# Top-k passes and tie rankings redistributed between the LRU and the split of k, with v, k and q split sooner

### What does this kernel compute?

```python
u = hn @ w_in                                   # hn: normed, modulated x
xa, za, q, k, v, zb, iq, ik, iw = jnp.split(u, IN_OFFSETS, axis=-1)
# group A
xa_c, conv_new = causal_conv(xa, conv_buf, conv_w, conv_b)
h, h_last = rg_lru(xa_c, h0, w_r, b_r, w_i, b_i, lru_lambda, reset_first)
ya = rms_norm(h.astype(dt), g_a) * jax.nn.silu(za)
# group B
...
s = jnp.einsum('bthd,bsd->bths', iq, ik_all)
score = jnp.einsum('bths,bth->bts', jax.nn.relu(s), iw)
score = jnp.where(adm[None], score, neg)        # adm: block-causal, chunks of 64
_, idx = lax.top_k(score, topk)                 # 256 keys a query (144 for the sample)
...
logits = jnp.einsum('bthgd,btkhd->bthgk', qg, kg) * (HEAD_DIM ** -0.5)
p = jax.nn.softmax(logits, axis=-1)
o = jnp.einsum('bthgk,btkhd->bthgd', p, vg)
yb = rms_norm(ob.astype(dt), g_b) * jax.nn.silu(zb)
y = jnp.concatenate([ya, yb], axis=-1) @ w_out
x_out = x + gate[:, None] * y                   # then a final rms_norm
```

### Which lines change?

The tie rankings get an order of their own (tiles 2, 8, 7, 6, 3, 4, 5). 17 bit passes stand before the LRU and 17 parts in its slots: the other 14 bit passes, the closing step of the search, and the rankings of tiles 2 and 8. Behind the LRU come the rankings of 7 and 6, then VectorE's half of the k split, then 3 and 4, the root-mean-square, and 5. The rankings use three pairs of scratch tiles, so that they overlap neither what the LRU uses nor k. v is split after z_b block 2 (before: 3), k after block 4 (before: 5), and the sums of squares of the LRU are turned after block 5 (before: 4). q_raw and q_hi lie behind k_raw, so the first q load waits for the turned cached keys in place of the k split. The third turned tile of the probabilities (pt_hi_last) waits for the store of z_b block 6 alone; the wait for all z_b stores moves to the first square of the attention output.

```diff
+RANK_TILES = (2, 8, 7, 6, 3, 4, 5)
+EARLY_RANKS = 2
+RANKS_BEFORE_K = 4
 PICK_PARTS = TOP_BIT + 2 + len(PICK_TILES)
-BITS_BEFORE_LRU = 16
-PARTS_IN_SLOT = [0, 1, 0, 1] + [1] * 12
+BITS_BEFORE_LRU = 17
+PARTS_IN_SLOT = [3, 1, 1, 1] + [1] * 11 + [0]
...
+    early_rank = at("early_rank", [P, 640], F32, z.end)
+    early_eq = at("early_eq", [P, 640], BF16, z.end + nbytes([P, 640], F32))
     kv_rows = z.take("kv_rows", [P, 2, NT, P], F32)
...
+    late_rank = at("late_rank", [P, 768], F32, zone_scores + 4 * score_at(6))
+    late_eq = at("late_eq", [P, 768], BF16, zone_scores + 4 * score_at(7))
...
-    q_raw = z.take("q_raw", [P, GROUP, P], F32)
     pt_lo = [z.take(f"pt_lo_{n}", [P, 512], F32R) for n in range(PT_TILES)]
-    q_hi = z.take("q_hi", [P, NH, P], F32R)
     q_lo = z.take("q_lo", [P, NH, P], F32R)
     inv_rows = z.take("inv_rows", [P, 512], F32)
+    z = Zone(zone_kv + nbytes([P, NKV, NKEY], F32))
+    q_raw = z.take("q_raw", [P, GROUP, P], F32)
+    q_hi = z.take("q_hi", [P, NH, P], F32R)
...
     def load_values():      # on SyncE
+                sp.wait_ge(bias_done, EARLY_RANKS)
...
     def load_q(p_):         # on SyncE; now issued behind store_zb(4)
                 if p_ == 0:
-                    sp.wait_ge(k_lo_done, 1)
-                    sp.wait_ge(k_lo_dve, 1)
+                    sp.wait_ge(ck_t, 2)
...
             for m in range(1, 4):
                 load_w(J_ZB + 4 + m, ZB + (4 + m) * P)
                 store_zb(m)
-            load_keys()
-            for m in range(4, 6):
-                store_zb(m)
+                if m == 2:
+                    load_keys()
+            store_zb(4)
+            load_q(0)
+            store_zb(5)
...
     # GpSimd, per z_b block m
                 scale_zb(m)
-                if J_ZB + 3 + m < J_END:
-                    split_w(J_ZB + 3 + m, (J_ZB + 3 + m) % 2)
-                if m == 3:
+                if m == 2:
                     pool.wait_ge(v_hi_done, 2)
                     pool.tensor_tensor(v_lo[:, 0:12, :], ...)
...
+                if J_ZB + 3 + m < J_END:
+                    split_w(J_ZB + 3 + m, (J_ZB + 3 + m) % 2)
-                if m == 5:
+                if m == 4:
                     pool.wait_ge(k_hi_done, 1)
                     pool.tensor_tensor(k_lo[:, 0, :], ...)
                 if m == 6:
+                    pool.wait_ge(k_lo_done, 1)
+                    pool.wait_ge(k_lo_dve, 1)
                     split_q(0)
...
     # ScalarE, per z_b block m
-                if m == 3:
+                if m == 2:
                     act.wait_ge(v_in, 48)
                     nc.scalar.activation(v_hi[:, 0:12, :], ...)
...
-                if m == 5:      # copies of the turned cached keys, then k_hi
+                if m == 4:
...
-                if m == 4:      # ssq, lasts_t
+                if m == 5:
...
+                    root(2)
                 if m == 6:
                     split_q(0)
-                    root(2)
...
     def square_out(p_):
+                if p_ == 0:
+                    for s in range(2):
+                        act.wait_ge(staged[s], 16 * 9)
...
                     if n == PT_TILES - 1:
-                        for s in range(2):
-                            act.wait_ge(staged[s], 16 * 9)
+                        act.wait_ge(staged[(J_ZB + 6) % 2], 16 * 9)
...
     # TensorE: the turns of the cached keys go before z_b block 5,
     # the sums of squares and the last states behind it
+            pe.wait_ge(ck_in, 16)
+            for g in range(NKV):
+                if g == 1:
+                    pe.wait_ge(gate_read, 1)
+                ...
+            project(J_ZB + 5, S_ZB + 5, (J_ZB + 5) % 2)
             pe.wait_ge(hsq_step, 17)
+            pe.wait_ge(ck_read, 2)
...
     # VectorE, behind the LRU
-            for n in range(BITS_BEFORE_LRU + sum(PARTS_IN_SLOT), PICK_PARTS):
+            k_after = TOP_BIT + 2 + RANKS_BEFORE_K
+            for n in range(BITS_BEFORE_LRU + sum(PARTS_IN_SLOT), k_after):
                 pick_part(n)
-            dve.wait_ge(bias_done, len(PICK_TILES))
+            dve.wait_ge(bias_done, RANKS_BEFORE_K)
             dve.wait_ge(k_hi_done, 1)
             V.tensor_tensor(k_lo[:, 1, :], k_raw[:, 1, :], f32(k_hi[:, 1, :]), ALU.subtract).then_inc(k_lo_dve, 1)
+            for n in range(k_after, PICK_PARTS - 1):
+                pick_part(n)
             dve.wait_ge(ssa_read, 2)
             inv_rms(2, ssq[:, 1, :], rstd[:, 1, :])
+            pick_part(PICK_PARTS - 1)
+            dve.wait_ge(bias_done, len(PICK_TILES))
```

More of the change, by code:

```diff
@@ L756, in load_values, with load_q @@
                     "l b (s p) g d -> p (l b s) (g d)", p=P)).then_inc(ck_in, 16)
+            def load_q(p_):
+                i, g = PASSES[p_]
+                t0, rows_ = tile_at(i)
+                if p_ == 0:
+                    sp.wait_ge(ck_t, 2)
+                    for s in range(2):
+                        sp.wait_ge(staged[s], 16 * 4)
+                if p_ >= 1:
+                    sp.wait_ge(q_lo_done, p_)
+                heads = slice(GROUP * g, GROUP * (g + 1))
+                sp.dma_start(q_raw[:, :, 0:rows_],
+                             q_s[heads, :, t0:t0 + rows_].rearrange("h p t -> p h t")).then_inc(q_in[g], 16)
             load_w(J_ZB + 4, ZB + 4 * P)
@@ L817, in load_y @@
                 sp.dma_start(y_raw[:, e % 2, :, 0:rows_], y_s[half, :, :, t0:t0 + rows_].rearrange("k p t -> p k t")).then_inc(y_in[e % 2], 16)
-            load_q(0)
             store_zb(6)
@@ L1358, in _ @@
                     nc.scalar.activation(k_hi[:, :, :], k_raw[:, :, :], ACT.Copy).then_inc(k_hi_done, 1)
+                if m == 5:
+                    act.wait_ge(ssa_ready, 1)
+                    nc.scalar.activation(ssq[:, 1, 0:8], ps[:, 6, 0:16:2], ACT.Copy).then_inc(ssa_read, 1)
+                    nc.scalar.activation(ssq[0:T_SAMPLE, 1, 8:9], ps[0:T_SAMPLE, 6, 16:17], ACT.Copy).then_inc(ssa_read, 1)
+                    act.wait_ge(lasts_ready, 1)
+                    nc.scalar.activation(lasts_t[:, :], ps[0:64, 7, 0:P], ACT.Copy).then_inc(lasts_read, 1)
+                    root(2)
                 if m == 6:
                     split_q(0)
-                    root(2)
             slot = (J_ZB + 7) % 2
@@ L1677, in _ @@
                     project(i * 2 + (J_ZB + m), i * 2 + (S_ZB + m), (J_ZB + m) % 2)
+            pe.wait_ge(ck_in, 16)
+            for g in range(NKV):
+                if g == 1:
+                    pe.wait_ge(gate_read, 1)
+                for t in range(4):
+                    x = nc.tensor.transpose(ps[:, 6 + g, P * t:P * (t + 1)], cache_k_rows[:, t, P * g:P * (g + 1)], ident[:, :])
+                x.then_inc(ck_t, 1)
+            project(J_ZB + 5, S_ZB + 5, (J_ZB + 5) % 2)
             pe.wait_ge(hsq_step, 17)
+            pe.wait_ge(ck_read, 2)
             for i in range(NT):
@@ L1685, in _ @@
             pe.wait_ge(lru, 57)
-            pe.wait_ge(gate_read, 1)
             nc.tensor.transpose(ps[0:64, 7, 0:P], lasts[:, :, :].rearrange("p v b -> p (v b)"), ident[:, :]).then_inc(lasts_ready, 1)
[L1688 to L1695, removed]
             project(J_ZB + 6, S_ZB + 6, (J_ZB + 6) % 2)
@@ L1751, in _ @@
                 if c == 1:
-                    pe.wait_ge(ck_read, 2)
+                    pe.wait_ge(ssa_read, 2)
+                    pe.wait_ge(lasts_read, 1)
                     pe.wait_ge(k_lo_done, 1)
@@ L2126, in rank_ties @@
                 out = bias[0:r, bias_at(i):bias_at(i) + n]
-                eq, rank = tie_eq[0:r, 0:n], tie_rank[0:r, 0:n]
+                place = RANK_TILES.index(i)
+                if place < EARLY_RANKS:
+                    eq, rank = early_eq, early_rank
+                elif place < RANKS_BEFORE_K:
+                    eq, rank = tie_eq, tie_rank
+                else:
+                    eq, rank = late_eq, late_rank
+                eq, rank = eq[0:r, 0:n], rank[0:r, 0:n]
+                if place < EARLY_RANKS:
+                    for q in range(2):
+                        dve.wait_ge(kv_out[q], 64)
                 choose(V.tensor_scalar(x, x, cell(sign, i), None, ALU.mult))
@@ L2148, in pick_part @@
                 else:
-                    rank_ties(PICK_TILES[n - TOP_BIT - 2])
+                    rank_ties(RANK_TILES[n - TOP_BIT - 2])
             for n in range(BITS_BEFORE_LRU):
```

### Where does the old version spend its time?

The page is one execution under the profiler, slowest core; times in us unless marked ns, Lnnn a source line. Parts: engine busy times, 40 slices in busy tenths (PEclk is TensorE's granted clock), DMA queues, the critical chain, the costliest instruction groups (busy, mean ns, idle before and its releaser), DMA issues.

```text
span 1089.5 us, 15866 instructions
## 1 busy us (share of the span) xinstructions
PE 1004.8 (92%) x5658; PEld 901.9 (83%) x5658; DVE 755.4 (69%) x1687; ACT 511.1 (47%) x857; POOL 386.3 (35%) x247
## 2 busy tenths in 40 slices
PE   5989999999999999999999956988898789999995
PEld 3678999999989999999999955677776578888773
DVE  1677888999972669999989993666666426543345
ACT  4435666112224777777763116667776425111110
POOL 0223567211112455555566722343322323222120
PEclk9989999999999999999999988999999989999998
DMA  9612001322351222222235303244323327332221
GB/s 300 207 43 70 20 2 60 101 80 81 101 142 47 78 66 67 68 75 83 83 99 181 99 28 110 69 111 105 92 76 97 78 58 241 94 100 87 78 68 58
DMA packets 128283, 100.79 MB, mean 93 GB/s; under 512 B 12176, under 2 KB 119200, under 8 KB 128224
## 3 DMA queue, kind: packets, MB, share of 16 engines
q1 hardware_dynamic: 128224, 100.04, 31.1%
HBM read 74.04 MB, written 25.99 MB: 92 GB/s over the span
## 4 chain that ended last, share of the span: by engine, by line
PE 74%; DVE 11%; ACT 5%; issue 4%; DMA 2%; SPq 1%; POOL 1%; DVEq 0%; ACTq 0%
PE ps L589 22%; PE ps L590 21%; PE ps L591 21%; PE ps L1774 2%; DMA q_raw<-q_scratch 2%; PE ps L1504 2%; PE ps L1598 2%; DVE tie_rank L2133 2%; PE ps L1599 1%; PE ps L1489 1%; DVE bias L2064 1%; PE ps L1667 1%; DVE bias L2138 1%; DVE pt_lo L2273 1%; DVE tie_eq L2136 1%
## 5 line engine op out<-in xcount | busy, mean ns | idle before, releaser
L589 PE MATMUL ps<-h_hi,w_hi 128*128 128x364 f32 (+1 forms) x984 | 325.5, 331 | 4.8 <-DVE h_lo L1960 4.1
L590 PE MATMUL ps<-h_lo,w_hi 128*128 128x364 f32 (+1 forms) x984 | 324.4, 330 | 0.0
L591 PE MATMUL ps<-h_hi,w_lo 128*128 128x364 f32 (+1 forms) x984 | 324.1, 329 | 0.0
L2064 DVE TENSOR_SCALAR_CACHE_REDUCE bias<-scores,thr,pick 128x1024 bf16<-128x1024 f32 (+6 forms) x217 | 210.0, 968 | 0.0
L908 POOL TENSOR_TENSOR w_lo<-w_raw,w_hi 128x1024 fp32r<-128x1024 f32 (+1 forms) x41 | 100.1, 2443 | 297.5 <-ACT w_hi L1102 227.5
L589 PEld LDWEIGHTS ps<-h_hi,w_hi 128*128 128x128 f32 (+1 forms) x984 | 184.6, 188 | 7.1 <-issue 4.2
L590 PEld LDWEIGHTS ps<-h_lo,w_hi 128*128 128x128 f32 (+1 forms) x984 | 184.8, 188 | 2.0
L591 PEld LDWEIGHTS ps<-h_hi,w_lo 128*128 128x128 f32 (+1 forms) x984 | 184.6, 188 | 0.7
L1021 POOL TENSOR_TENSOR y_lo<-y_raw,y_hi 128x1024 fp32r<-128x1024 f32 (+1 forms) x18 | 41.7, 2319 | 125.6 <-ACT y_hi L1383 125.6
L1117 ACT ACTIVATE stage<-ps 128x364 f32<-128x364 f32 (+1 forms) x54 | 24.4, 473 | 113.6 <-PE ps L591 113.5
L1102 ACT ACTIVATE w_hi<-w_raw 128x1024 fp32r<-128x1024 f32 (+1 forms) x41 | 43.2, 1054 | 54.7 <-PE ps L591 52.5
(11 more groups left out here) (261 smaller groups left out, 2088.6 us busy)
## 6 DMA issues: line engine op xcount, KB each, us to landing
w_raw<-in_w_in SPq DMA_DIRECT2D x40, 512.0 KB, 4.6
w_mod_raw<-in_w_mod SPq DMA_DIRECT2D x8, 1024.0 KB, 12.6
y_raw<-y_scratch SPq DMA_DIRECT2D x16, 512.0 KB, 4.4
wo_raw<-in_w_out SPq DMA_DIRECT2D x10, 512.0 KB, 4.9
q_scratch<-stage SPq DMA_DIRECT2D x8, 546.0 KB, 3.6
y_scratch<-y_a SPq DMA_DIRECT2D x8, 546.0 KB, 3.6
zb_scratch<-stage SPq DMA_DIRECT2D x8, 546.0 KB, 3.8
x_in<-in_x_prompt SPq DMA_DIRECT2D x8, 512.0 KB, 8.1
```

The lines of the kernel that those rows point to most:

```text
L589: nc.tensor.matmul(out, w_part_hi, x_hi, start=first, stop=False)
L590: nc.tensor.matmul(out, w_part_hi, x_lo, start=False, stop=False)
L591: return nc.tensor.matmul(out, w_part_lo, x_hi, start=False, stop=last)
L2064: counted[i] = choose(V.tensor_scalar(bias[0:r, bias_at(i):bias_at(i) + n], tile_scores(i), limit, start, op, ALU.add, accum_out=cell(coun ...
```

### How fast was the old version?

| what | number |
|---|---|
| median of 3 runs | 1088.55 us |
| the profiled execution | 1091.28 us, span 1089.5 us |
| TensorE (PE) busy | 1004.8 us, 92% of the span |
| VectorE (DVE) busy | 755.4 us, 69% |
| ScalarE (ACT), GpSimd (POOL) busy | 511.1 us, 386.3 us |
| one tile of one bit pass (line 2064, VectorE) | 217 of them, mean 968 ns |
| mean granted TensorE clock | 0.975 of full speed |

### What happened to the run time?

Change in run time: -1.4%.

The changed kernel took 1072.66 us, the median of 4 runs (1070.13 to 1075.49), beside 1088.38 us for the kernel before: ratio 0.9855, 95% interval 0.9833 to 0.9878. Timed again beside the experiments it took 1071.29 us (6 runs, 1067.06 to 1074.14), ratio 0.9831 (0.9808 to 0.9854). So it is 15.7 to 18.0 us faster, 1.2 to 1.9% by the two intervals. The profiled execution took 1075.49 us with a span of 1073.7 us, 15.8 us under the span before.

What follows compares the result with a forecast made beforehand. VectorE's queue between LRU and attention was taken to hold TensorE 15.7 us before the logits. Terms -15.7 - 3 - 2 + 3, about -17 us, gave 1071.5 us, range 1066 to 1079.

Steps and rivals of the forecast that it cites:

- idle time in the LRU takes added work: VectorE's LRU waits: about 20 us of passes fit the first slot, 6.8 us the third; the LRU should not stretch.
- the two rankings in the LRU: VectorE in the LRU: rankings of tiles 2 and 8, 8.5 us together, fit into slots freed by bit passes.
- 3 us of new wait: Before VectorE's first logits: late rankings start after the k split, which waits for ScalarE, and run beside GpSimd's splits; costs 3 us.
- the third turned tile: Third turned tile no longer waits for the last z_b store: up to 3 of its 3.9 us come back.
- 2 us of clock: TensorE's first logits, 0.52 to 0.66 us a matmul behind the gap, run at full clock, gaining about 2 us.

### Why was the prediction right?

The prediction was 1071.5 us, range 1066 to 1079, faster at 0.94; the kernel took 1072.66 and, timed again, 1071.29 us (1088.38 and 1089.27 before). The mechanism held and so did the size of the whole; three of its terms did not have the sizes given, and one of the reasons for a fourth did not come true.

**The main cause.** The kernel is faster because VectorE's queue between the LRU and attention no longer holds up TensorE. Before, TensorE stood 15.69 us behind its last full projection; seven rankings, VectorE's half of the k split, the q load and the q split followed one another on that path. After, k and q are ready in time (the low part of q, the last of them, at 640.8 us; forecast for 641), TensorE goes straight on into the logits at 641.8 us and waits 2.65 us later for VectorE: 13.0 us less. Counted from the first row of the LRU (its first convolution on ScalarE), VectorE's first logits come 14.3 us sooner (313.0 us behind it in place of 327.3), and in the span's time the last accumulation of the output comes 15.8 us sooner.

**Both halves are needed, and the deal of parts is the larger.** With the old deal put back (search end and all seven rankings behind the LRU) the kernel took 1082.58 us against 1071.29 for the changed one, and the stretch from the first row of the LRU to VectorE's first logits took 322.6 us against 313.0. With only the old order behind the LRU put back (k split behind all rankings, q load behind that) it took 1076.99 us, and the stretch 316.7 us. The two losses of the traces, 9.7 and 3.7 us, make 13.4 of the 14.3 us. The two by the times, 11.3 and 5.7 us, are 1.6 and 2.0 us larger; the medians of the changed kernel itself, 1072.66 and 1071.29 us, are 1.4 us apart. No run undid both halves at once, or the sooner splits of v and k alone, so what these splits are worth, and where the last 0.9 us come from, stays open.

**Right: idle time in the LRU takes added work.** The prediction put about 27 us of passes into VectorE's waits at the first and third slots. VectorE's waits there for `mult` fell from 43.6 to 17.3 us, and TensorE's projections did not stretch: from the first row of the LRU to their end it is 309.9 us before (331.4 to 641.3; the forecast read this end as 641.1) and 309.8 after (332.1 to 641.8, where the logits begin).

**Wrong in size: the two rankings in the LRU.** The step said that tiles 2 and 8 need 8.5 us and fit into slots freed by bit passes. They took 21.6 us. The 8.5 us had been read where GpSimd had no work; in the LRU it splits weights and convolutions. VectorE's last y_a ended at 581.3 instead of 572.6 us; the v load, which waits for GpSimd's square of that last step, began at 584.2 instead of 579.6. A scan's own time was known from the same trace beside GpSimd (8.25 us where its neighbours took about 1.5), but that price was laid on the late rankings only. The place was not at fault: with the old deal put back, the same two rankings stood behind the LRU, beside GpSimd's split of v, and took 21.7 us.

What stretches a ranking was shown on that of tile 6: with GpSimd's split of v taken away (zeros from ScalarE as the low part of v), it went from 20.6 to 10.5 us. For tiles 2 and 8 it is read from the rows, where operations of both engines stand side by side. The Trainium skill, in "SBUF — State Buffer", section "Who interferes with whom", says that the port pair which VectorE and GpSimd share is locked for a whole instruction and that "the other **fully blocks**". The trace agrees on the blocking: the scan of tile 6 that began at 603.01 us ended at 609.77, 1.9 us after GpSimd's row ended at 607.89, and its own time is 2.08 us; GpSimd's next split, begun meanwhile at 608.27, took 3.71 us where 2.40 is usual. By the rows the scan was held through three rows of GpSimd, two of which began after it did (at 603.53 and 605.89 us), so a waiting operation can lose more than the rest of one row. The same section of the Trainium skill excepts `tensor_scalar` in the form that writes its accumulator, and the trace agrees: 1.15 us with GpSimd at work and 1.15 without.

**Right number, one of two reasons: 3 us of new wait.** It measured 2.65 us. One reason given was that the k split, and with it all behind it, would wait for the high part of k from ScalarE. VectorE never stood for it: the rankings of tiles 7 and 6 took so long beside GpSimd (581.5 to 615.7 us) that the high part was there first. The other reason, that the three late rankings run beside GpSimd's splits, came true: those of tiles 3 and 4 took 9.9 and 6.9 us, where with GpSimd idle they take 4.4 us (tile 3, in the kernel before) and 5.2 us (tile 4, with the old deal put back). With the v split gone VectorE did stand 8.02 us for the high part of k, and yet TensorE's wait was 0.39 us. So it is the stretched rankings, and not the wait for the high part of k, that leave the last 2.65 us. The forecast gave its two reasons one price of 3 us and no sum for it, so that the number fits is partly luck.

**Right in place, smaller: the third turned tile.** Up to 3 us were to come back. With that one wait put back, the trace was 1.9 us longer by the logits of tile 3, the same as from the kernel before to the changed one (40.6 and 38.75 us from the first logits). It is not the full 2.9 us by which that wait fell, probably because the z_b and q loads behind the same store come late in either case (the q load at 659.0 us in the changed kernel, at 658.7 with the wait put back). The medians differ by 5.3 us, at a lower mean clock (0.975 in four of five executions against 0.979 to 0.988); the part beyond 1.9 us stays open.

**Came in part: 2 us of clock.** The first two heads' logits do run at 0.33 to 0.34 us a matmul now, but behind the new 2.65 us wait there is half clock again: matmuls from 646.3 to 649.4 us take 0.51 to 0.53 us. Before, those from 657.0 to about 662 us did. From the first logits to the end of the projection behind them TensorE took 8.9 us before (657.01 to 665.90) and 8.1 us after (641.82 to 652.54, less the 2.65 us), so some 0.8 of the 2 us came. The windows of the trace before, then of the changed kernel's (length, busy time of each engine with instructions, granted clock, DMA share, GB/s):

```profile
650.00:660.00 10.00, 2.90 (x8) 2.43 (x9) 4.17 (x14) 5.03 (x7) 1.26 (x1) 0.50 0.37 108
```

```profile
640.00:645.00 5.00, 3.03 (x18) 2.71 (x17) 4.72 (x7) 1.76 (x2) 0.85 (x1) 1.00 0.49 164
645.00:650.00 5.00, 4.32 (x16) 4.32 (x17) 2.37 (x10) 3.88 (x10) 0.00 (x0) 0.66 0.00 0
650.00:655.00 5.00, 3.63 (x24) 3.09 (x22) 0.58 (x1) 2.21 (x4) 1.88 (x1) 1.00 0.00 0
```

A granted 0.66 is a stretch partly at 1.2 and partly at 2.4 GHz. In the kernel without the v split, where the wait was 0.39 us, the clock stayed at 1.00 from 640 to 660 us.

The sum, then: 14.3 us at the first logits, 13.0 of them the wait and 1.1 the clock of the first two heads (2.35 us before, 1.21 after), and 1.9 us by the third tile, together 16.2 us. The forecast said about 17 (its terms add up to 17.7). The span fell by 15.8 us, since this execution came to the LRU 0.7 us later.

### What carries over to other kernels?

Work moved off a critical queue should be costed where it lands: the same VectorE operations cost 8.5 us beside an idle GpSimd and 21.6 us beside a busy one. The `tensor_scalar` that also writes an accumulator did not stretch (1.15 us either way), so of the operations here that is the one to place beside GpSimd. When a wait ends behind a chain of queue items, put the item that another engine needs (here one half of a split) ahead of those that only the same engine needs, and issue the load behind it early; here the kernel with either measure alone took 5.7 or 11.3 us longer than with both (3.7 and 9.7 us at the first logits). Compare traces over the stretch that the change touches, and from a row ahead of it: from the span's start the two losses looked smaller by as much as 3 us, because executions had come to that stretch at different times. After such a change ask again what the last wait is: it was no longer k or q but the rankings themselves, stretched beside GpSimd.

### What was not expected of the hardware?

A TensorE wait of 2.65 us was followed by half clock from 646.3 to about 649.4 us, although matmuls had run without a gap until 643.0 us, and the first ones after the wait still ran at full speed (0.34 to 0.44 us); a wait of 0.39 us at the same place was followed by none, and so was one of 1.95 us in the kernel before (ended at 674.0 us, granted clock 1.00 from 670 to 680 us). Runs of one and the same program differed by 7 us (1067.06 to 1074.14), the shorter with the higher mean granted clock (0.988 and 0.979). Part of such differences lies far from the change: the LRU began at 330.2 and 330.4 us in the two traces whose first 30 us show a granted clock of 1.00, at 331.4 to 332.1 us in the four with 0.94, and at 333.3 us in the one with 0.89.
